# A split-precision projection with its tokens cut 240 and 280, high and low part of x in one matmul of 480 columns

## The edit

The 520 tokens are cut into 240 and 280. For the 240, high and low part of x (now two planes of one tensor) are the moving data of one matmul of 480 columns against the high weights; it writes two regions of one PSUM bank, one with wh·xh and one with wh·xl. The product wl·xh of 240 columns goes on top of the second region. The 280 keep three matmuls, in the next bank. The second region and the 280 lie side by side in PSUM, so an evacuation reads 520 columns at once, and one more operation adds the first region. The input projection (the first ten slabs) uses six matmuls of 240 and 280 columns that add up in place.

```diff
-HT = T // 2
+HA = 240
...
-        xh = at("xh", [P, KT_D, T], F32R, o_xn)
-        xl = at("xl", [P, KT_D, T], F32R, o_xn + KT_D * T * 4)
+        x2 = at("x2", [P, 2, KT_D, T], F32R, o_xn)
+        xh, xl = x2[:, 0], x2[:, 1]
...
+        def pair(b):
+
+            start = 512 * (b + 1) - HA
+            return ps[:].rearrange("p b c -> p (b c)")[:, start:start + T]
+
+        def high_a(b):
+            return ps[:, b, 512 - 2 * HA:512 - HA]
...
+            def bank_a(b):
+                return ps[:, b, 512 - HA:512]
+
+            def bank_b(b):
+                return ps[:, b + 1, 0:T - HA]
+
+            def bank_b_products(b, wh, x, k, first, last):
+
+                pe.matmul(bank_b(b), wh, x[:, 0, k, HA:T], start=first, stop=False)
+                return pe.matmul(bank_b(b), wh, x[:, 1, k, HA:T], start=False, stop=False)
+
+            def dense(b, wh, wl, x, k, first, last, b_ready=None):
+
+                wide = ps[:, b, 512 - 2 * HA:512].rearrange("p (o c) -> p o c", o=2)
+                pe.matmul(wide, wh, x[:, :, k, 0:HA], start=first, stop=last)
+                if b_ready is not None:
+                    pe.wait_ge(*b_ready)
+                bank_b_products(b, wh, x, k, first, last)
+                pe.matmul(bank_a(b), wl, x[:, 0, k, 0:HA], start=False, stop=last, skip_group_check=True)
+                return pe.matmul(bank_b(b), wl, x[:, 0, k, HA:T], start=False, stop=last)
+
+            def dense_apart(b, wh, wl, x, k, first, last):
+
+                for part in range(2):
+                    pe.matmul(bank_a(b), wh, x[:, part, k, 0:HA], start=(first and part == 0), stop=False)
+                bank_b_products(b, wh, x, k, first, last)
+                pe.matmul(bank_a(b), wl, x[:, 0, k, 0:HA], start=False, stop=last)
+                return pe.matmul(bank_b(b), wl, x[:, 0, k, HA:T], start=False, stop=last)
...
-                        for h in range(2):
-                            if h1_ready is not None and (k, t, h) == (0, 0, 1):
-                                pe.wait_ge(*h1_ready)
-                            pe.matmul(out[h], wh, hi[h], start=(first and k == 0), stop=False)
-                            pe.matmul(out[h], wh, lo[h], start=False, stop=False)
-                        for h in range(2):
-                            ins = pe.matmul(out[h], wl, hi[h], start=False, stop=(last and k == nk - 1))
+                        ins = dense(4 * parity + 2 * t, wh, wl, x, k0 + k, first and k == 0, last and k == nk - 1,
+                                    h1_ready if (k, t) == (0, 0) else None)
...
+                        ins = (dense_apart if s < S0["out_ab"] else dense)(2 * t, wh, wl, x2, k, k == 0, k == 7)
...
             def add_group(name, g):
 
                 dve.wait_ge(slab_done, S0[name] + (g + 1) * (3 if name[:4] == "down" else 1))
+                rows = [res[:, 2 * g + t, :] for t in range(2)]
+                tt(rows[0], grp(g % 2, 0), rows[0], ALU.add)
+                ch.link(tt(rows[1], grp(g % 2, 1), rows[1], ALU.add))
                 for t in range(2):
-                    for h in range(2):
-                        r = res[:, 2 * g + t, h * HT:(h + 1) * HT]
-                        ins = tt(r, ps[:, 4 * (g % 2) + 2 * t + h, 0:HT], r, ALU.add)
+                    ins = tt(rows[t][:, 0:HA], high_a(4 * (g % 2) + 2 * t), rows[t][:, 0:HA], ALU.add)
                 ins.then_inc(b_free, 1)
...
                         a, u = grp(r, 0), grp(r, 1)
-                        tt(gbuf[r][:, 2:2 + HT], a[:, 0, :], rstd[:, 0:HT], ALU.mult)
-                        tt(gbuf[r][:, 2 + HT:2 + SEQ], a[:, 1, 0:SEQ - HT], rstd[:, HT:SEQ], ALU.mult)
+                        extra = [t2[:, HA * t:HA * (t + 1)] for t in range(2)]
+                        tt(extra[0], high_a(4 * r), rstd[:, 0:HA], ALU.mult)
+                        tt(gbuf[r][:, 2:2 + SEQ], a[:, 0:SEQ], rstd[:, 0:SEQ], ALU.mult)
                         tt(gbuf[r][:, 2 + SEQ:].rearrange("p (b c) -> p b c", c=3)[:, :, 2],
-                           a[:, 1, SEQ - HT:HT], rstd[:, SEQ:T], ALU.mult).then_inc(a_free, 1)
-                        tt(halves(hf[r][:]), u, halves(rstd[:]), ALU.mult).then_inc(b_free, 1)
+                           a[:, SEQ:T], rstd[:, SEQ:T], ALU.mult).then_inc(a_free, 1)
+                        tt(extra[1], high_a(4 * r + 2), rstd[:, 0:HA], ALU.mult)
                         dve.wait_ge(a_free, g + 1)
+                        tt(gbuf[r][:, 2:2 + HA], gbuf[r][:, 2:2 + HA], extra[0], ALU.add)
+                        tt(hf[r][:], u, rstd[:], ALU.mult).then_inc(b_free, 1)
+                        dve.wait_ge(b_free, g + 1)
+                        ch.link(tt(hf[r][:, 0:HA], hf[r][:, 0:HA], extra[1], ALU.add))
```

More of the change, by code:

```diff
@@ L115, in build_step @@
         w_l = [at(f"w_l{i}", [P, 8, 256], F32R, o_whl + (2 + i) * SLAB * 4) for i in range(2)]
-        hh = at("hh", [P, NF, T], F32R, o_h)
-        hl = at("hl", [P, NF, T], F32R, o_h + NF * T * 4)
+        h2 = at("h2", [P, 2, NF, T], F32R, o_h)
+        hh, hl = h2[:, 0], h2[:, 1]
         sq = at("sq", [P, 2, T], F32, o_tmp)
@@ L346, in build_step @@
                                                      sem("rs_mm"))
+        def pair(b):
[3 more added lines that the diff above has]
+            return ps[:, b, 512 - 2 * HA:512 - HA]
         def stat_ps(n):
             b = {0: 6, 5: 0}.get(n, 4)
-            return ps[:, b:b + 2, 0:HT]
+            return pair(b)
         def norm_tile(n):
@@ L359, in build_step @@
         col = lambda name, n: vecs[:, VC[name] + n:VC[name] + n + 1]
-        halves = lambda a: a.rearrange("p (h c) -> p h c", h=2)
         def grp(parity, tile):
-            return ps[:, 4 * parity + 2 * tile:4 * parity + 2 * tile + 2, 0:HT]
+            return pair(4 * parity + 2 * tile)
         LAST_READ = {"out_ab": (S0["up0"], 0), "in_c": (S0["out_c"], 7), "out_c": (S0["up1"], 14 + 21)}
@@ L541, in norm_root @@
                 act.wait_ge(setup_v, 2)
-                return act.activation(halves(norm_tile(n)[:]), stat_ps(n), ACT.Sqrt, scale=1.0 / D,
+                return act.activation(norm_tile(n)[:], stat_ps(n), ACT.Sqrt, scale=1.0 / D,
                                       bias=epsc[:]).then_inc(rms_done, 1)
@@ L622, in _ @@
                 act.wait_ge(gate_mm, n + 1)
-                act.activation(halves((rr if w == 0 else ii)[:, j, :]), ps[:, 3 + 2 * (n % 2):5 + 2 * (n % 2), 0:HT],
+                act.activation((rr if w == 0 else ii)[:, j, :], pair(3 + 2 * (n % 2)),
                                ACT.Sigmoid, bias=col("rg_ba" if w == 0 else "rg_bx", j)).then_inc(sig_done, 1)
@@ L868, in _, with use_slab @@
         def _(pe):
-            def use_slab(slot, parity, s, first, last, xhi, xlo, k0=0, nk=8, x_wait=None, middle=None, t1_free=None,
+            def bank_a(b):
[19 more added lines that the diff above has]
+                return pe.matmul(bank_b(b), wl, x[:, 0, k, HA:T], start=False, stop=last)
+            def use_slab(slot, parity, s, first, last, x, k0=0, nk=8, x_wait=None, middle=None, t1_free=None,
                          read=None, h1_ready=None):
@@ L882, in use_slab @@
                         wl = w_l[slot][:, k, t * P:(t + 1) * P]
-                        out = [ps[:, 4 * parity + 2 * t + h, 0:HT] for h in range(2)]
-                        hi = [xhi[:, k0 + k, h * HT:(h + 1) * HT] for h in range(2)]
-                        lo = [xlo[:, k0 + k, h * HT:(h + 1) * HT] for h in range(2)]
-                        for h in range(2):
-                            if h1_ready is not None and (k, t, h) == (0, 0, 1):
-                                pe.wait_ge(*h1_ready)
-                            pe.matmul(out[h], wh, hi[h], start=(first and k == 0), stop=False)
-                            pe.matmul(out[h], wh, lo[h], start=False, stop=False)
-                        for h in range(2):
-                            ins = pe.matmul(out[h], wl, hi[h], start=False, stop=(last and k == nk - 1))
+                        ins = dense(4 * parity + 2 * t, wh, wl, x, k0 + k, first and k == 0, last and k == nk - 1,
+                                    h1_ready if (k, t) == (0, 0) else None)
                     if read is not None and k < 7:
@@ L905, in stats @@
                     pe.wait_ge(s_, v_)
-                for h in range(2):
+                b = {0: 6, 5: 0}.get(n, 4)
+                for out, lo, hi in ((bank_a(b), 0, HA), (bank_b(b), HA, T)):
                     for t in range(2):
-                        ins = pe.matmul(stat_ps(n)[:, h, :], ones[:], (acc1 if n == 1 else acc)[:, t, h * HT:(h + 1) * HT],
-                                        start=(t == 0), stop=(t == 1))
+                        ins = pe.matmul(out, ones[:], (acc1 if n == 1 else acc)[:, t, lo:hi], start=(t == 0), stop=(t == 1))
                 ins.then_inc(stat_mm, 1)
@@ L1047, in _ @@
                     pe.wait_ge(sig_done, n - 1)
-                for h in range(2):
```

(75 more changed lines are left out.)

## The computation

```python
# layer 0: DSA attention || RG-LRU, layer 1: chunked gMLP; each followed by a ConvFFN
q, k, v, qi, ki, wi, g, xr = split_cols(hn @ w_in, AB_SPLITS)           # 1024 -> 2440
out = jnp.concatenate([attn, rg], axis=-1) @ w_out                       # 1024 -> 1024

u, v = split_cols(jax.nn.gelu(hn @ w_in + b_in), (D_C, D_C))             # 1024 -> 2048
out = (u * chunk_mix(v, s_w, s_b)) @ w_out                               # 1024 -> 1024

def conv_ffn(hn, buf, w_up, cw, cb, w_down):
    g, u = split_cols(hn @ w_up, (D_FF, D_FF))                           # 1024 -> 5632
    gc, new_buf = causal_dwconv(g, buf, cw, cb)
    return (jax.nn.gelu(gc) * u) @ w_down, new_buf                       # 2816 -> 1024
```

## The kernel as it stood

| | |
|---|---|
| time, median of 3 | 1291.17 us (1290.16 to 1291.98) |
| profiled execution, span | 1290.2 us |
| PE busy | 1252.8 us, 97% of the span |
| PE weight loads busy | 1213.3 us, 94% |
| VectorE busy | 695.4 us, 54% |
| ScalarE busy | 464.6 us, 36% |
| GpSimd busy | 186.6 us, 14% |
| granted PE clock | 0.9 or more in 39 of 40 slices |
| chain that ended last | PE 91%, VectorE 5%, issue 1%, ScalarE 1% |

### One profiled run, no edit

One profiled execution on the slowest core, in us unless ns is written; L12 is line 12 of the kernel. 1 busy time (PEld: TensorE's weight loads), 2 busy tenths in 40 slices (PEclk: granted clock), 3 DMA queues, 4 the chain that ended last, 5 costly groups with the idle time before them and its releaser, 6 DMA issues.

```text
span 1290.2 us, 24720 instructions
## 1 busy us (share of the span) xinstructions
PE 1252.8 (97%) x10118; PEld 1213.3 (94%) x10122; DVE 695.4 (54%) x1294; ACT 464.6 (36%) x539; POOL 186.6 (14%) x281
## 2 busy tenths in 40 slices
PE   6999998899999999999999999999999999999997
PEld 5979995678999999999999999999999999999996
DVE  5468897776365555555323346547555555542222
ACT  5242336652243334333222244344433334331110
POOL 1001002135221111111001110034111111110000
PEclk9999999999999999999999999999999999999997
DMA  6664312023032222222223231222222222222211
GB/s 222 170 121 139 123 34 80 1 101 99 1 137 98 98 90 75 96 98 90 90 90 102 98 131 66 98 68 82 84 96 98 98 92 74 94 90 91 90 63 66
DMA packets 26595, 120.40 MB, mean 93 GB/s; under 512 B 7880, under 2 KB 9224, under 8 KB 14504
## 3 DMA queue, kind: packets, MB, share of 16 engines
q1 hardware_dynamic: 21784, 107.67, 24.6%
q0 software_dynamic: 2048, 10.54, 2.4%
q10 hardware_dynamic: 2704, 1.35, 0.4%
HBM read 115.94 MB, written 3.61 MB: 93 GB/s over the span
## 4 chain that ended last, share of the span: by engine, by line
PE 91%; DVE 5%; issue 1%; ACT 1%; DMA 0%; DVEq 0%; SPq 0%; ACTq 0%
PE ps L889 22%; PE ps L890 22%; PE ps L892 22%; PE ps L1022 4%; PE ps L1025 3%; PE ps L1023 3%; PE ps L1294 2%; PE ps L971 2%; PE ps L1297 1%; PE ps L1295 1%; PE ps L955 1%; DVE xc L1565 1%; PE ps L936 1%; PE ps L1074 1%; PE ps L1095 1%
## 5 line engine op out<-in xcount | busy, mean ns | idle before, releaser
L889 PE MATMUL ps<-xh,w_h 128*128 128x260 f32 x1664 | 435.9, 283 | 0.1
L890 PE MATMUL ps<-xl,w_h 128*128 128x260 f32 x1664 | 434.5, 283 | 0.0
L892 PE MATMUL ps<-xh,w_l 128*128 128x260 f32 x1664 | 334.3, 282 | 0.0
L889 PEld LDWEIGHTS ps<-xh,w_h 128*128 128x128 f32 x1664 | 313.9, 189 | 0.5 <-DVE ut L2049 0.3
L890 PEld LDWEIGHTS ps<-xl,w_h 128*128 128x128 f32 x1664 | 313.3, 188 | 0.1
L1420 DVE TENSOR_TENSOR w_l<-w_raw,w_h 128x2048 fp32r<-128x2048 f32 (+1 forms) x94 | 213.0, 2266 | 158.4 <-ACT w_h L528 158.3
L892 PEld LDWEIGHTS ps<-xh,w_l 128*128 128x128 f32 x1664 | 256.1, 188 | 0.0
L528 ACT ACTIVATE w_h<-w_raw 128x2048 fp32r<-128x2048 f32 (+1 forms) x50 | 92.3, 1846 | 256.0 <-PE ps L892 209.3
L890 PE MATMUL ps<-hl,w_h 128*128 128x260 f32 x704 | 183.9, 282 | 0.0
L889 PE MATMUL ps<-hh,w_h 128*128 128x260 f32 x704 | 183.5, 282 | 0.0
L892 PE MATMUL ps<-hh,w_l 128*128 128x260 f32 x704 | 141.9, 283 | 0.0
(11 more groups left out here) (330 smaller groups left out, 1557.8 us busy)
## 6 DMA issues: line engine op xcount, KB each, us to landing
w_raw<-in_wstream SPq DMA_DIRECT2D x86, 1024.0 KB, 4.8
w_raw<-in_wstream SPq DMA_DIRECT2D x8, 768.0 KB, 4.1
res<-in_x_t SPq DMA_DIRECT2D x4, 520.0 KB, 7.2
out_y<-yt SPq DMA_DIRECT2D x8, 260.0 KB, 2.2
tab<-bias_by_distance SPq DMA_DIRECT2D x16, 128.0 KB
wor<-in_wstream SPq DMA_DIRECT2D x4, 512.0 KB, 5.7
wm<-in_sgu_w ACTq DMA_DIRECT2D x1, 512.0 KB, 3.5
sb_b<-in_sgu_b ACTq DMA_DIRECT2D x1, 512.0 KB, 4.2
```

The source lines that it names most:

```text
L889: pe.matmul(out[h], wh, hi[h], start=(first and k == 0), stop=False)
L890: pe.matmul(out[h], wh, lo[h], start=False, stop=False)
L892: ins = pe.matmul(out[h], wl, hi[h], start=False, stop=(last and k == nk - 1))
```

## A guess before measuring

The prediction took TensorE to set the end, busy for 97% of the span; 1,312 steps with one matmul fewer at 12 ns give 15 us less. It forecast 1,275 us, likely between 1,250 and 1,287; faster 0.78.

## Measured

About level: a run takes 0.26% more time than it did.

The changed kernel took 1294.89 us (median of 9 runs, 1291.88 to 1297.04), the kernel before 1291.86 us (9 runs, 1290.03 to 1292.33). The ratio is 1.0026, with a 95% interval of 1.0016 to 1.0035: some 3 us slower, where 15 us less had been forecast. The profiled execution has a span of 1293.7 us, against 1290.2.

A forecast was written before the change was run, and what follows sets the result against it.

The forecast's parts named there:

- The bound: Whole kernel: TensorE sets the end, busy for 97% of the span, its projection matmuls back to back, 0.72 us a step.
- the fixed cost: Projection matmuls: about 12 ns of each 120 ns is not streaming; one matmul fewer in 1,312 steps saves 15 us.
- low gain: Projection steps: if matmuls of 240 columns stay at 120 ns, only about 7 us is won.
- high one: Projection steps: if 120 ns is a floor that 280 columns also fit under, a step falls to about 690 ns, winning 40 us.
- The extra adds: VectorE, ConvFFN up stage: adds of about 0.4 us each, some 1.5 us a slab, stay off the path within 4.87 us waits.
- The tail: Behind the last slab: VectorE's extra adds of 240 columns cost perhaps 1 us.
- The feared fall to the plain float32 rate: Projections: 1,792 matmuls of 240 columns cost 0.29 us more each, 520 us, time about 1,810 us; slower in all 0.14.

## Review

### Why the prediction was wrong

The main cause of the outcome: one matmul fewer saves some 5 ns a step and not the 12 that were forecast, the uneven cut takes some 3 of these 5 back, and the longer evacuation then holds TensorE up for 3.8 us in the chunked gMLP of layer 1. With the evacuation in one operation and the six matmuls put back in that gMLP's input projection alone (in_c), the kernel took 1292.03 us, against 1294.89 us with the change and 1291.5 us for the kernel before in runs beside it.

**The bound was right.** The prediction said that TensorE sets the end, with its matmuls back to back at 0.72 us a step of 1,560 columns. That held: a step took 0.72 us after the change too, and 0.71 with its columns in four matmuls. TensorE still sets the end; the waits that came with the change stand nearly all in in_c and at the start of the projection behind it (out_c).

**The step that failed is the fixed cost.** The prediction took the 120 ns between two matmuls of 260 columns, subtracted 108 ns of streaming at 2.4 GHz, and called the other 12 ns a cost of each matmul; one fewer in 1,312 steps would then save 15 us. One width can't tell a fixed cost from a slower rate per column. The widths of the change can: 240, 260, 280, 480 and 512 columns stood 110, 120, 129, 219 and 232 ns apart, which is about 0.45 ns a column and 3 ns besides. More than half of the 12 ns goes with the columns, and the columns did not change. With the merged matmul cut in two again in 1,040 steps the kernel took 6.4 us more, and with a step's 1,560 columns in four matmuls instead of five it took 6.6 us less: 5 to 6 ns a matmul in whole-kernel time, half of what was forecast (the intervals of the runs leave 1.5 to 3 ns either way, an estimate). Whole slabs of the up stage say the same. They came 11.41 us apart with four matmuls a step, 11.47 with five, and 11.55 with six in 12 of 16 steps, which is 4 and 7 ns a matmul. The line through the distances misses part of this because the place in a step counts too: the last matmul of 280 columns stood 131 ns from the next, the two others 128 and 129. Why is not settled.

The range of the prediction went by the same fixed cost. Its low gain, 7 us if 240 columns stay at 120 ns, comes to some 5 us in its own terms ((12 - 8) ns x 1,312); its high one, 40 us, needed 120 ns to be a floor. Neither was so: 240 columns took 110 ns and 280 took 129.

The Trainium skill, "TensorE: Matmul & The Clock Gate", section "Wait — 56ns, not 53.3ns?", gives N / 2.4 GHz and about 2.5 ns for back-to-back matmuls of N columns at the full clock. The small fixed part is near the 3 ns of the distances here, and below the 4 to 7 ns of whole slabs. The rate agrees for bf16: two matmuls of 512 columns were 0.59 us under way and three 0.81, so 0.22 us each. It does not for the fp32r matmuls of these projections (float32, rounded), where 512 columns took 232 ns; the measurement decides.

**The cut itself costs, and the prediction gave it nothing.** Slabs with six matmuls of 240 and 280 columns took 11.55 us where six of 260 took 11.50, and with the merge 11.47. So the merge brings 0.08 us a slab (5 ns a step) and the cut, with the layout that came with it, takes 0.05 of it back. Some 2 ns a step remain, by estimate 1,312 x 2 ns = 2.6 us; the up and down stages, 1,056 of these steps, got 1.5 us shorter. The first ten slabs, which have the cut without the merge, only pay: 11.57 and 11.51 us became 11.65 and 11.60 in the second and third slab.

**The extra adds were judged from one stage.** The prediction read VectorE's idle time in the ConvFFN up stage (4.87 us in each slab) and concluded that the adds stay off the path. That is right there: 3.2 us of idle time are left. It never looked at in_c, where the tiles alternate within four banks and VectorE has the normalization of eight tiles to do between its evacuations. VectorE's evacuations there before, one operation each:

```profile
801.60 0.69 DVE L2049 TENSOR_TENSOR ut<-ps,rstd 128x520 f32<-128x520 f32 x1
...
809.01 0.69 DVE L2049 TENSOR_TENSOR ut<-ps,rstd 128x520 f32<-128x520 f32 x1
```

The timeline of VectorE there, after:

```profile
803.15 0.40 DVE L2072 TENSOR_TENSOR xn<-ps,rstd 128x240 f32<-128x240 f32 x1
803.47 0.69 DVE L2073 TENSOR_TENSOR ut<-ps,rstd 128x520 f32<-128x520 f32 x1
804.19 0.41 DVE L2074 TENSOR_TENSOR ut<-ut,xn 128x240 f32<-128x240 f32 x1
804.52 3.44 DVE L2081 SCALAR_TENSOR_TENSOR vtc<-vtc,vecs,xn 128x520 f32<-128x520 f32 x5
...
808.51 2.29 DVE L1438 TENSOR_TENSOR w_l<-w_raw,w_h 128x2048 fp32r<-128x2048 f32 x1
810.72 0.68 DVE L2052 TENSOR_TENSOR vtc<-ps,sb_b 128x512 f32<-128x512 f32 x1
811.32 0.40 DVE L2072 TENSOR_TENSOR xn<-ps,rstd 128x240 f32<-128x240 f32 x1
811.63 0.69 DVE L2073 TENSOR_TENSOR ut<-ps,rstd 128x520 f32<-128x520 f32 x1
812.35 0.41 DVE L2074 TENSOR_TENSOR ut<-ut,xn 128x240 f32<-128x240 f32 x1
```

There is no idle time in these rows: the queue is the path. Each evacuation is three operations in place of one, from the first start to the end of the last 1.45 us instead of 0.70. The next two views follow it on, ScalarE's timeline and then TensorE's, both after:

```profile
812.80 0.73 ACT L835 ACTIVATE ut<-ut,vecs 128x520 f32<-128x520 f32 x1 [6.95 <-DVE ut L2074]
813.43 0.58 ACT L826 ACTIVATE vnat<-ps 128x512 f32<-128x512 f32 x1
```

```profile
814.06 1.16 PE L1394 MATMUL ps<-wm,vnat 128*128 128x128 f32 x8 [2.44 <-ACT vnat L826]
```

ScalarE waits for the last add (812.35) with its gelu, and the copy of the transposed values stands behind that gelu in its queue; TensorE waits 2.44 us for the copy. Before, this wait was 0.21 us: there was no slack, and that could be read in the kernel before:

```profile
811.00 1.16 PE L1377 MATMUL ps<-wm,vnat 128*128 128x128 f32 x8 [0.21 <-ACT vnat L819]
```

At the start of out_c TensorE waits 1.72 us for the last add of in_c:

```profile
850.75 0.48 PE L890 MATMUL ps<-x,w_h 128*128 128x480 f32 x1 [1.72 <-DVE ut L2074]
```

About half of this wait is not the number of operations: that one add took 1.29 us where the others took 0.41, while GpSimd was at work (its rows are at the end). A third wait of this kind is small: 0.4 us at the start of layer 0's up stage, for the last add of the output projection before it.

**The tail** was priced at 1 us more and cost nothing: from the last matmul of the projections to the end it is 17.4 us after and 17.5 before (one wait for the last add grew from 0.2 to 0.6 us). The feared fall to the plain float32 rate did not come either; 240 columns took 110 ns.

### What to carry to other kernels

Before you price a matmul that is to be merged or cut, find two widths in the trace: what one width shows beyond its columns at full clock may be a slower rate, and then it does not go away with the count. Read the slack of an evacuation in every stage in which it stands, not in the roomiest, and look for the stage where the engine's queue has no idle time. An evacuation that is cut into a read of PSUM and an add in SBUF has one more step that GpSimd can hold up. A change that saves 2 ns a step in 1,312 steps is undone by one engine queue that runs 2 us late in two places.

### What the runs showed of the hardware

An fp32r matmul takes about 0.453 ns a column here (512 columns in 232 ns), at a granted clock of 2.4 GHz; a bf16 matmul of the same width takes about 0.22 us. In the up stage of layer 0 the first matmul of an accumulation takes 222 ns for 480 columns, those that add to it 218. What makes the fp32r matmuls longer was not tried.

One added operation ran three times as long as elsewhere. VectorE's timeline at the end of in_c, after, and GpSimd's under it:

```profile
848.68 0.69 DVE L2073 TENSOR_TENSOR ut<-ps,rstd 128x520 f32<-128x520 f32 x1
849.40 1.29 DVE L2074 TENSOR_TENSOR ut<-ut,xn 128x240 f32<-128x240 f32 x1
850.62 1.26 DVE L2060 TENSOR_TENSOR ut<-ut,zs 128x8 f32<-128x8 f32 x1
```

```profile
844.09 7.77 POOL L2136 TENSOR_TENSOR x<-ut,x 128x520 fp32r<-128x520 f32 x6 [88.07 <-ACT x L554]
```

This is the add that the start of out_c waits for. It reads two tiles in SBUF and took 1.29 us instead of 0.41 while GpSimd was at its own two-input operations of 1.3 us each (7.77 us for six); 8 elements took 1.26 us there instead of 0.16. The operation before it, with one input from PSUM, took its usual 0.69. The Trainium skill, "SBUF — State Buffer", section "SBUF: two separate sides", says that a VectorE operation with two SBUF inputs and a GpSimd operation that reads SBUF take a port pair in turn, each for its whole length; this trace agrees. So the added step was of the kind that can be held up there, and the one that it stands behind was not. In the kernel before, the evacuation at this place was done in 0.70 us, and only the operations behind it, for which TensorE did not wait, were held up (8 elements in 0.95 us).
